# Split projections from weighted, unnormalised x, with the sums of squares taken later

## The diff under test

The first pass over the projections uses x times both norms' weights, without the reciprocal roots, split into a high and a low part of its own. The sums of squares are folded by VectorE to two tiles and summed on TensorE behind chunks 3 and 6. The heads are scaled by the product of the reciprocal roots, eight heads at a time; h and the normalised x are written during chunks 9 to 12. The NSA gates follow the sixteen chunks. The loads of compression data and alibi start after the sixteen chunks, as the new high and low parts use their place. The compression blocks are built between the splits behind token chunks 2 and 3, the decay operations are spread over the feature chunks 8 to 13, and merge gate chunks 5, 12 and 13 stand elsewhere.

```diff
+    def wide_hi_act(act, i, g):
+        nc.scalar.activation(wide_hi[:, i, :], x[:, i, :], ACT.Copy, scale=g[:, i:i + 1]).then_inc(wide_high, 1)
+
+    def wide_lo_dve(dve, k, g):
+        dve.wait_ge(wide_high, 2 * k + 2)
+        for i in (2 * k, 2 * k + 1):
+            ins = nc.vector.scalar_tensor_tensor(wide_lo[:, i, :], x[:, i, :], g[:, i:i + 1],
+                                                 wide_hi[:, i, :].bitcast(F32), ALU.mult, ALU.subtract)
+        ins.then_inc(wide_split, 1)
...
+    def fold_dve(dc, v):
+
+        dc.link(nc.vector.tensor_tensor(v[:, 0:4, :], v[:, 0:4, :], v[:, 4:8, :], ALU.add))
+        nc.vector.tensor_tensor(v[:, 0:2, :], v[:, 0:2, :], v[:, 2:4, :], ALU.add).then_inc(sq_folded, 1)
+
+    def split_pe(pe):
+        g, c = TC["p_split"], CH["p_split"]
...
+        for n in range(16):
+            pe.wait_ge(tile_copied, g + n - 1)
+            r = arrived(pe, Step(n), 1, c)
+            out = bank(n % 2, 0)
+            for k in range(KD):
+                if n == 0 and k % 2 == 0:
+                    pe.wait_ge(wide_split, k // 2 + 1)
+                ins = exact(out, wt(r, k), (wide_hi[:, k, :], wide_lo[:, k, :]), k == 0, k == KD - 1)
+            ins.then_inc(chunk_done, 1)
+            if n == 3:
+                pe.wait_ge(sq_folded, 1)
+                folded(sq, 7)
+            if n == 6:
+                pe.wait_ge(sq_folded, 2)
+                folded(sq2, 5)
+        gates_pe(pe)
+
+    def split_act(act):
+        for k in range(4):
+            act.wait_ge(x_part, 12 + k + 1)
+            wide_hi_act(act, 2 * k, g_both)
+            wide_hi_act(act, 2 * k + 1, g_both)
+            if k == 2:
+                walk_act(act, Step(CH["p_split"] - 1), 1, 0)
+        for k in range(4):
+            nc.scalar.activation(sq[:, 2 * k:2 * k + 2, :], x[:, 2 * k:2 * k + 2, :], ACT.Square).then_inc(sq_part, 1)
+        for n in range(16):
+            act.wait_ge(chunk_done, CH["p_split"] + n + 1)
+            copy_heads(act, None, Step(n), TC["p_split"], heads).then_inc(tile_copied, 1)
+            split_hi(act, Step(n), 1, CH["p_split"] + RING)
+            if n < 4:
+                for i in (2 * n, 2 * n + 1):
+                    nc.scalar.activation(sq2[:, i, :], x[:, i, :], ACT.Square, scale=par_("fin1", i)).then_inc(sq2_part, 1)
...
+        gates_act(act)
+
+    def split_dve(dve, dc):
+        last = CH["p_split"]
+        r4, r5, both = rstd, rope_a, rope_b
...
+        walk(-3)
+        residual_add_dve(dve, 3, last, 0)
+        residual_add_dve(dve, 3, last, 1)
+        wide_lo_dve(dve, 0, g_both)
+        residual_add_dve(dve, 3, last, 2)
+        wide_lo_dve(dve, 1, g_both)
+        residual_add_dve(dve, 3, last, 3)
+        wide_lo_dve(dve, 2, g_both)
+        wide_lo_dve(dve, 3, g_both)
+        walk(-2)
+        walk(-1)
+        dve.wait_ge(sq_part, 20)
+        fold_dve(dc, sq)
+        for n in range(4):
+            walk(n)
+        dve.wait_ge(sq2_part, 8)
+        fold_dve(dc, sq2)
...
+        for k in range(KD):
+            nc.vector.scalar_tensor_tensor(h_f[:, k, :], x[:, k, :], g_both[:, k:k + 1], both, ALU.mult, ALU.mult)\
+                .then_inc(h_tile, 1)
+            if k == 3:
+                walk(9)
+        walk(10)
...
+        def scale(i):
+            dve.wait_ge(tile_copied, TC["p_split"] + 4 * i + 4)
+            nc.vector.tensor_tensor(heads[:, 8 * i:8 * i + 8, :], heads[:, 8 * i:8 * i + 8, :],
+                                    both[0:HD].unsqueeze(1).broadcast_to([HD, 8, T]), ALU.mult).then_inc(heads_scaled, 1)
+
+        scale(0)
+        walk(13)
+        for k in range(4):
+            low(k)
+        walk(14)
+        scale(1)
+        walk(15)
+        scale(2)
+        walk_dve(dve, Step(0), 1, CH["p_tok"])
+        scale(3)
...
     def gate_bank(g):
-        return (2 if g < 14 else 6) + g % 2
+        return 0 if g == 5 else (2 if g < 14 else 6) + g % 2
...
         gate_pe(pe, 4)
+        gate_pe(pe, 5)
         for j in range(n):
             sums_behind(j)
-            if j % 4 == 3:
-                gate_pe(pe, 5 + j // 4)
+            if j == 3:
+                gate_pe(pe, 6)
+        pe.wait_ge(gate_raw, 6)
...
-    def cmp_dve(dve, dc):
-        dve.wait_ge(s_cmp, 16 * 4)
-        dve.wait_ge(tile_copied, TC["p_tok"])
+    def cmp_blocks_dve(dve, dc):
         dc.mark(nc.vector.memset(blk_k, 0.0))
         dc.link(nc.vector.memset(blk_v, 0.0))
-
+        dve.wait_ge(s_cmp, 16 * 4)
+        dve.wait_ge(heads_scaled, NWIDE // 4)
...
-        feat_act(act, 6, 10)
+        feat_act(act, 6, 8)
+        act.wait_ge(tile_copied, TC["p_feat"] + 8)
+        ac.link(nc.scalar.activation(h_tmp, hf, ACT.Abs))
+        feat_act(act, 8, 9)
+        ac.link(nc.scalar.activation(h_tmp, h_tmp, ACT.Exp, scale=-1.0))
+        feat_act(act, 9, 10)
...
-            pool.wait_ge(chunk_done, CH["ffn1"])
+            pool.wait_ge(chunk_done, CH["p_split"] + NWIDE)
             pool.dma_start(wk_s, wcmpk).then_inc(s_cmp, 16)
...
-            norm_pe(pe, 16)
-            norm_pe(pe, 20)
-            gates_pe(pe)
-            project_pe(pe, "p_split", 16, hb=HP[5])
-            tokens_pe(pe, "p_tok", 6)
+            split_pe(pe)
+            tokens_pe(pe, "p_tok", 6, hwait=HP[5])
             cmp_pe(pe)
...
+            gate_pe(pe, 12)
             pe.wait_ge(o_read, HB["end"])
             turn_out_pe(pe, 4)
+            gate_pe(pe, 13)
             hg_pe(pe)
...
+            for n in (1, 2):
+                walk_dve(dve, Step(n), 1, CH["p_tok"])
+            cmp_blocks_dve(dve, dc)
+            for n in (3, 4, 5):
+                walk_dve(dve, Step(n), 1, CH["p_tok"])
             cmp_dve(dve, dc)
```

More of the change, by code:

```diff
@@ L134 @@
 GT = 8
+NWIDE = 16
 GSCALE = 2.0 ** 14
@@ L194, in build @@
     tabs = l_.take(NPAR)
-    ones, eps = l_.take(T), l_.take(1)
+    ones, eps, g_both = l_.take(T), l_.take(1), l_.take(KD)
     O_NORM = l_.at
@@ L239, in build @@
     sq, h_f = at(O_HF, KD, T), at(O_HF + KD * T, KD, T)
+    sq2 = h_f
+    wide_hi, wide_lo = at(O_OT, KD, T, dt=F32R), at(O_OT + KD * T, KD, T, dt=F32R)
     c_ = Area(O_OT, O_HF)
@@ L322, in build @@
     x_normed = sem("x_normed")
+    wide_high, wide_split = sem("unnormed_high"), sem("unnormed_pair_split")
+    sq2_part, sq_folded, square_scaled = sem("weighted_square_ready"), sem("squares_folded"), sem("second_sum_scaled")
+    heads_scaled = sem("heads_scaled")
     hi_done = sem("chunk_hi_ready")
@@ new lines, in residual_add_dve @@
+    def residual_add_dve(dve, stage, last, k):
+        if k < 3:
+            dve.wait_ge(pair_done, 3 * stage + k + 1)
+        else:
+            dve.wait_ge(chunk_done, last)
+        nc.vector.tensor_tensor(x[:, 2 * k:2 * k + 2, :], x[:, 2 * k:2 * k + 2, :],
+                                acc[:, k, :].rearrange("p (a t) -> p a t", a=2), ALU.add).then_inc(x_part, 1)
+    def fold_dve(dc, v):
+        dc.link(nc.vector.tensor_tensor(v[:, 0:4, :], v[:, 0:4, :], v[:, 4:8, :], ALU.add))
+        nc.vector.tensor_tensor(v[:, 0:2, :], v[:, 0:2, :], v[:, 2:4, :], ALU.add).then_inc(sq_folded, 1)
@@ new lines, in split_pe, with folded @@
+    def split_pe(pe):
+        g, c = TC["p_split"], CH["p_split"]
+        def folded(v, b):
+            for j in range(2):
+                ins = nc.tensor.matmul(ps[:, b, 0:T], ones[:, 0:P], v[:, j, :], start=j == 0, stop=j == 1)
+            ins.then_inc(sum_ready, 1)
+        for n in range(16):
[14 more added lines that the diff above has]
+        gates_pe(pe)
@@ new lines, in split_act @@
+    def split_act(act):
[14 more added lines that the diff above has]
+                    nc.scalar.activation(sq2[:, i, :], x[:, i, :], ACT.Square, scale=par_("fin1", i)).then_inc(sq2_part, 1)
+            if n == 4:
+                act.wait_ge(sum_ready, 5)
+                nc.scalar.activation(norm_t, ps[:, 7, 0:T], ACT.Sqrt, bias=eps[:, 0:1], scale=1.0 / D).then_inc(rms_ready, 1)
+            if n == 8:
+                act.wait_ge(square_scaled, 1)
+                nc.scalar.activation(norm_t, conv_u, ACT.Sqrt, bias=eps[:, 0:1], scale=1.0 / D).then_inc(rms_ready, 1)
+            if n == 13:
+                for k in range(4):
+                    act.wait_ge(h_tile, 2 * (HP[5] + k + 1))
+                    nc.scalar.activation(h_hi[:, 2 * k:2 * k + 2, :], h_f[:, 2 * k:2 * k + 2, :], ACT.Copy)\
+                        .then_inc(hi_part, 1)
+        gates_act(act)
@@ new lines, in split_dve, with walk, low @@
+    def split_dve(dve, dc):
+        last = CH["p_split"]
+        r4, r5, both = rstd, rope_a, rope_b
+        def walk(n):
+            walk_dve(dve, Step(last + n), 1, 0)
+        walk(-3)
[15 more added lines that the diff above has]
+        fold_dve(dc, sq2)
+        walk(4)
+        dve.wait_ge(rms_ready, 5)
+        dc.link(nc.vector.reciprocal(r4[:, :], norm_t[:, :]))
+        dc.link(nc.vector.tensor_tensor(conv_g, r4, r4, ALU.mult))
+        walk(5)
+        walk(6)
+        dve.wait_ge(sum_ready, 6)
```

(57 more changed lines are left out.)

## The program it belongs to

```python
x = x + conv_ffn(rmsnorm(x, ffn_norm[i]), ...)         # end of block one
x = rmsnorm(x, final_norm)                             # "fin1" in the kernel
h = rms_norm(x, norm_mix)                              # "mix2"
proj = h @ w_in                                        # all pieces below are split from it
o_sb  = stick_breaking_attention(sb_q, sb_k, sb_v)
o_nsa = nsa_attention(nsa_q, compressed / selected / window k and v, nsa_gates)
f = lower + (1 - lower) * sigmoid(hg_f)                # decay of the recurrence
o_hg = rms_norm(hgrn2_recurrence(silu(hg_q), log(f), 1 - f, hg_i)) * silu(hg_g)
m = g0 * (o_sb @ w_sb) + g1 * (o_nsa @ w_nsa) + g2 * (o_hg @ w_hg)   # g = sigmoid(merge gates)
x = x + m @ w_out
```

## Baseline

| what | value |
|---|---|
| median of three runs | 1883.3 us (1881.92 to 1883.71) |
| the profiled execution: its own time, its span | 1874.38 us, 1872.6 us |
| PE, DVE, ACT busy | 97%, 72%, 46% of the span |
| the chain that ended last | PE 82%, DVE 13%, ACT 3% |
| spacing of a chunk's matmuls in the chain, 645 to 652 us | 0.12 us |
| granted clock, 690 to 700 us and 700 to 740 us | 0.73, 1.00 |
| load of the alibi table, 1536 KB, issue to landing | 9.7 us |
| loads of the two compression weights, 512 KB each | 5.7, 5.8 us |

### One profiled run, no edit

The page is one execution under the profiler, slowest core; times in us unless marked ns, Lnnn a source line. Parts: engine busy times, 40 slices in busy tenths (PEclk is TensorE's granted clock), DMA queues, the critical chain, the costliest instruction groups (busy, mean ns, idle before and its releaser), DMA issues.

```text
span 1872.6 us, 38153 instructions
## 1 busy us (share of the span) xinstructions
PE 1819.0 (97%) x13818; PEld 1704.7 (91%) x13818; DVE 1344.8 (72%) x2415; ACT 870.3 (46%) x1310; POOL 20.3 (1%) x40
## 2 busy tenths in 40 slices
PE   9999999999999999999999999999999999999998
PEld 8999999988999989988799999999999888887886
DVE  5677888855888864445677579996777688885665
ACT  4344344454444345356555454554444344444444
POOL 0000000010000000000000000000000000000000
PEclk9999999999999999999999999999999999999999
DMA  5545554432555525332135434555454455555554
GB/s 212 185 136 176 188 174 146 159 122 86 188 187 175 187 77 182 133 113 79 46 113 169 139 133 168 169 180 179 161 169 164 157 169 172 172 171 183 194 192 137
DMA packets 79849, 292.26 MB, mean 156 GB/s; under 512 B 8912, under 2 KB 9072, under 8 KB 79392
## 3 DMA queue, kind: packets, MB, share of 16 engines
q1 hardware_dynamic: 79056, 287.93, 46.7%
q0 software_dynamic: 720, 3.32, 0.5%
HBM read 290.16 MB, written 1.05 MB: 156 GB/s over the span
## 4 chain that ended last, share of the span: by engine, by line
PE 82%; DVE 13%; ACT 3%; issue 1%; DMA 0%; SPq 0%; DVEq 0%; ACTq 0%
PE ps L490 19%; PE ps L439 18%; PE ps L440 18%; PE ps L441 18%; DVE m L413 4%; PE ps L1661 2%; DVE m L1564 2%; DVE m L1560 1%; PE ps L531 1%; PE ps L445 1%; DVE m L594 1%; DVE m L1568 1%; ACT m L401 1%; PE ps L828 1%; PE ps L827 1%
## 5 line engine op out<-in xcount | busy, mean ns | idle before, releaser
L439 PE MATMUL ps<-m,m 128*128 128x256 f32 x3312 | 956.4, 289 | 23.7 <-DVE m L413 5.5
L440 PE MATMUL ps<-m,m 128*128 128x256 f32 x3312 | 940.1, 284 | 0.0
L441 PE MATMUL ps<-m,m 128*128 128x256 f32 x3312 | 939.6, 284 | 0.0
L413 DVE TENSOR_TENSOR m<-m,m 128x1024 fp32r<-128x1024 f32 x542 | 659.1, 1224 | 331.1 <-ACT m L401 329.4
L439 PEld LDWEIGHTS ps<-m,m 128*128 128x128 f32 x3312 | 637.6, 193 | 39.6 <-issue 17.5
L401 ACT ACTIVATE m<-m 128x1024 fp32r<-128x1024 f32 x542 | 569.7, 1051 | 191.6 <-PE ps L441 190.0
L440 PEld LDWEIGHTS ps<-m,m 128*128 128x128 f32 x3312 | 638.2, 193 | 1.0 <-issue 0.5
L441 PEld LDWEIGHTS ps<-m,m 128*128 128x128 f32 x3312 | 638.0, 193 | 0.0
L490 PE MATMUL ps<-m,m 128*128 128x512 f32 x1536 | 358.5, 392 | 2.0 <-DVE m L1759 2.0
L490 PEld LDWEIGHTS ps<-m,m 128*128 128x128 f32 x1536 | 286.0, 188 | 61.2 <-issue 2.1
L1720 ACT ACTIVATE m<-m 128x256 fp32r (+1 forms) x128 | 53.4, 418 | 200.8 <-PE ps L490 192.9
(11 more groups left out here) (227 smaller groups left out, 1163.6 us busy)
## 6 DMA issues: line engine op xcount, KB each, us to landing
m<-stream SPq DMA_DIRECT2D x542, 512.0 KB, 3.4
m<-alibi_t POOLq DMA_DIRECT2D x1, 1536.0 KB, 9.7
m<-con SPq DMA_DIRECT2D x1, 1417.0 KB, 10.3
m<-xT SPq DMA_DIRECT2D x1, 1024.0 KB, 4.9
y<-m SPq DMA_DIRECT2D x4, 256.0 KB, 2.5
m<-wcmpk POOLq DMA_DIRECT2D x1, 512.0 KB, 5.7
m<-wcmpv POOLq DMA_DIRECT2D x1, 512.0 KB, 5.8
m<-fin POOLq DMA_DIRECT2D x1, 512.0 KB, 4.6
```

Of the source, the lines that this page charges most:

```text
L413: nc.vector.tensor_tensor(w_lo[:, r, :], raw[:, r, :], w_hi[:, r, :].bitcast(F32), ALU.subtract)\
L439: nc.tensor.matmul(out, lhs[0], rhs[0], start=start, stop=False, **kw)
L440: nc.tensor.matmul(out, lhs[0], rhs[1], start=False, stop=False, **kw)
L441: return nc.tensor.matmul(out, lhs[1], rhs[0], start=False, stop=stop, **kw)
```

## Forecast, written ahead of the run

TensorE was taken to bound the norms' stretch, 97% busy but partly fill. About 15 us from the early start plus about 7 us from removed waits made about 22 us: 1861.5 us predicted, range 1854 to 1871 us.

## Measured

New time over old: 0.9869, so faster.

The kernel after takes 1858.44 us, the median of four runs (1856.62 to 1860.35), against 1883.05 us before: 24.6 us less, ratio 0.9869 with a 95% interval of 0.9855 to 0.9883. The prediction was 1861.5 us.

What follows compares the result with a forecast made beforehand.

Steps and rivals of the forecast that it cites:

- the moved pieces: Elsewhere, waits of 3.7, 2.2 and 1.9 us; spreading decay operations and compression blocks and moving gate chunks returns about 7 us.
- the early start: Projections from unnormalised x: about 22 us earlier, less gates 4.30, sums about 0.9 and VectorE about 2; about 15 left.
- What bounds the stretch: At the two norms after the second FFN: TensorE bounds, 97% busy but partly fill; 23.5 us pass without a projection.
- The start of the second chunk: Second projection chunk: its weights ready at about 673 us, against 695.6 us before, about 22 us earlier.
- The sums: Two folded sums on TensorE among the projections: about 0.9 us given back.
- VectorE nearly full: During the sixteen chunks: splits, two normalisations of 3.26 us, reciprocals and head scaling give back about 2 us.
- The strongest way to slower: After the projections: late 2.5 MB loads and VectorE's longer queue stall TensorE over 22 us, ending near 1890 us; slower 0.03.
- The clock behind the gates: Behind the projections: the gates' thin matmuls may lower the granted clock again, costing token chunks what the first projection paid.

## Afterwards

### Why the prediction was right, and which of its terms were off

The main cause of the 24.6 us is that the sixteen projection chunks no longer wait for two norms. With that part alone the kernel took 1868.1 us, 15.3 us under the 1883.35 us of the kernel before, and its trace is 16 us ahead from the first compression matmul to the recurrence. The rest came from the moved pieces (the compression blocks, the decay operations and gate chunks 5, 12 and 13): alone they took the kernel before to 1873.52 us, 9.8 us less, and their trace is 8.0 us ahead at the recurrence. The forecast was about 15 us for the early start and about 7 us for the moved pieces.

- **What bounds the stretch.** The prediction said that TensorE bounds the stretch of the two norms, as it is 97% busy, but that part of this is fill, and that 23.5 us pass without a projection. The second half is right and the first is not: the 97% are of the whole kernel, and in this stretch the chain of the norms set the start. With their fill taken out TensorE was busy for 12.1 us of 23, in place of 21.2, and the time did not fall, it rose by 3.5 us. The chain is the squares and the root on ScalarE, the sums on TensorE, and the reciprocal and scaling on VectorE.
- **The start of the second chunk.** Forecast at about 673 us, 22 us earlier; it was 673.02 us, 22.6 us earlier. Adding up the residual add, the two halves of the split of x and the weight splits, each at the duration that its shape had nearby, was enough.
- **What the early start kept.** Counted from the end of the FFN the second chunk is 23.1 us earlier. The gates (3.65 us), the folded sums (1.72 us) and 2.9 us of waits with the token chunks came behind it, and a wait of 2.2 us for the compression blocks went: that makes 17.0 us, and at the first compression matmul the kernel is 17.1 us ahead.
- **The sums, mis-sized.** Two folded sums were put at 0.9 us together; they took 0.86 us each, 1.72 us. In the trace one fp32 matmul of 256 columns is two records of 0.21 us, and each sum of two such matmuls is four records. The gates were put at 4.30 us and took 3.65 us, so these two errors nearly cancel.
- **VectorE nearly full, which cost nothing where it was expected.** The prediction gave back 2 us for it during the sixteen chunks. From 675 us on TensorE had no gap there, with VectorE busy for 17.93 of the last 18.00 us. The loss came behind them and from something else, 2.9 us in front of the fifth token chunk and the first feature chunk; that its size is near the 2 us is luck. A weight chunk of the stream took 8.17 us to land (median 3.3 us) while 2.5 MB of compression and alibi data loaded, and VectorE then built the compression blocks, 5.6 us, ahead of the weight split that TensorE waited for. It took both. With the 1.5 MB alibi table loaded early the wait for the split was gone, and so it was in the kernel before with the moved pieces, where the blocks stand in the same place and nothing loads late. It was gone too with the late loads kept and the blocks put behind the token chunks; that profile, as the one with the early table, had a lower granted clock there, which hides a part of such a wait. The DMA share was 0.89 from 718 to 725 us and 0.68 in the 10 us behind. The Trainium skill's page "DMA: Bandwidth & Descriptors", section "Queues, rings and completion order", says that each DMA engine takes turns between the queues it has work for, packet by packet; the slower landing agrees with it.
- **The strongest way to slower.** The prediction feared that the late loads and VectorE's longer queue together would stall TensorE for over 22 us. That is what happened in kind, and the stall was 2.9 us. Loading the alibi table early took that wait away but not the time: 1859.67 us, where 1858.44 us stood.
- **The moved pieces.** About 7 us were forecast from waits of 3.7 us behind the decay operations, 2.2 us for the compression blocks and 1.9 us behind the last attention rows. All three went. The first two came back almost whole, as 3.9 and 1.8 us with the pieces moved alone. The third was mis-sized: the two gate chunks put there were followed by waits of 0.9 and 1.0 us in the recurrence. Gate chunk 5 changed a wait of 2.1 us for one of 2.4 us. From the first stick-breaking scores to the sums of the next norm, where all three gate chunks stand, the kernel became 1.3 us shorter, 214.8 us in place of 216.1. What goes beyond the 7 us in the traces went with the granted clock: from the last compression matmuls to the first stick-breaking scores the kernel after gained 5.5 us and not 3.7, the other 1.6 us with a clock of 0.92 where it was 0.87 before and 0.84 with the pieces alone.
- **The clock behind the gates.** The prediction allowed that the gates' thin matmuls might bring the granted clock down again behind the projections. In the profile of the kernel after it stayed at 1.00 from 718 to 735 us; in two kernels with the same gates in the same place it was 0.72 and 0.75 from 723 to 728 us. So that this cost is missing from the profile is luck. Over the whole kernel the mean granted clock was 0.995 in this execution and 0.991 in two that took some 3.5 us more, and no trace shows where they lost it. Before, the first projection chunk ran at 0.50 from 690 to 695.5 us, which is the 1.2 GHz level, and that is no longer so: these 2.5 us or so are part of the 22.6.

### What to carry to other kernels

Where a norm stands in front of a linear projection, the scale of each token can be put behind the projection: the multiplications then start on weighted x, and the sum, the root and the reciprocal run beside them. Here the gain was the chain from the residual add to the first matmul, less what still had to be done on the same engine, and it could be summed from rows. A busy engine is no proof of a bound when its program holds fill; and where buffers are lent to the new step, look at what now loads late, next to which stream, and what stands in the queue of the engine that has to take up the late chunk.

### What the runs showed of the hardware

Taking away 24 fill matmuls under the two norms cost 3.5 us (1.7 to 5.3 us). Behind the gap the granted clock was 0.58 for 10 us, where it was 0.73 with the fill, with TensorE 100% busy in both. And the same thin stretch, 16 fp32 matmuls of 24 columns (32 records) in about 3.6 us between dense ones, was followed by a clock of 1.00 in one profile and of 0.72 and 0.75 in two others, each of another kernel. The Trainium skill's page "TensorE: Matmul & The Clock Gate", Part 1, says that the count of slow matmuls varies from run to run with the state of the clock gate at the kernel's start; these three profiles fit that. A difference of 1 to 2 us that lies in one such stretch of one profile is therefore not by itself the change's.
